# Final LayerNorm of a two-layer decoder step on rows of features, with later stores of x

### Which function is being tuned?

```python
def layer_norm(x, g, b):
    xf = x.astype(jnp.float32)
    mu = jnp.mean(xf, -1, keepdims=True)
    var = jnp.mean(jnp.square(xf - mu), -1, keepdims=True)
    return ((xf - mu) * lax.rsqrt(var + NORM_EPS) * g + b).astype(x.dtype)

def trunk_layer(x, ...):
    ...
    sub = (jax.nn.sigmoid(mg_pool) * b_pool + jax.nn.sigmoid(mg_attn) * b_attn) @ w_out
    r = DN_ALPHA * x + sub + jax.nn.sigmoid(x @ ple_gate) * (p_i @ ple_proj)
    return layer_norm(r, ln_g, ln_b), lat, k_rope, v_ext[:, -POOL_BUF:]
```

### What does the change do?

In the last layer the border's scheme runs to the end: shift, sums, squares and moments are made there too, and the gain and bias become scale and bias per partition in `affine`, with a third row of constants in LNC. The rows of the last chunk's upper half get them on VectorE. TensorE then turns the finished rows in MR, ScalarE copies the first 512 columns of every tile out of PSUM (and the second 512 of the first three tiles), VectorE the second 512 of the rest, and each half is stored by itself. The token statistics, the gain pass on GpSimd and the bias pass on VectorE are gone. Apart from that, the stores of x at the start of both layers are issued behind the first two copies out of PSUM and behind the landing of the third weight block.

```diff
 LAST = DEPTH - 1
-TAIL = "ABACBADCB"
+HALF_D = D_MODEL // 2
+TAIL = "BCDBCDBCD"
 POOL_WINDOWS = (2, 4, 8, 16)
...
         IDS = sb("IDS", [1, DEC * N_PAGES], I32)
-        LNR, LNC = sb("LNR", [4 * KD, P]), sb("LNC", [P, 2, 2, KD])
+        LNR, LNC = sb("LNR", [6 * KD, P]), sb("LNC", [P, 2, 3, KD])
         SEL = sb("SEL", [P, N_HEADS])
...
         QA, RV, DV = at("QA", 12 * ROW, [P, T]), at("RV", 13 * ROW, [P, T]), at("DV", 8 * ROW, [P, T])
-        D2 = at("D2", 34 * ROW, [P, WIDTHS[0]])
-        GB, BB = (nc.alloc_sbuf_tensor_at(n, [P, D_MODEL], F32, offset=X_AT + 2 * KD * ROW - 4096 * (j + 1)) for j, n in enumerate(("GB", "BB")))
+        D2 = at("D2", 14 * ROW, [P, WIDTHS[0]])
         YT = nc.alloc_sbuf_tensor_at("YT", [P, TT, D_MODEL], F32, offset=X_AT)
...
             for a, src in enumerate((lng, lnb)):
-                sp.dma_start(LNR[2 * KD * a:2 * KD * (a + 1), :], src[0:2, :].rearrange("r (k p) -> (r k) p", p=P)
+                sp.dma_start(LNR[3 * KD * a:3 * KD * (a + 1), :], src[:, :].rearrange("r (k p) -> (r k) p", p=P)
                              ).then_inc(ln_in, 16)
...
-            sp.wait_ge(i_done, 4 * DUOS * DEPTH)
-            sp.dma_start(GB[:], lng[DEPTH:DEPTH + 1, :].to_broadcast([P, D_MODEL])).then_inc(const_in, 16)
-            sp.dma_start(BB[:], lnb[DEPTH:DEPTH + 1, :].to_broadcast([P, D_MODEL])).then_inc(const_in, 16)
             for t in range(TT):
+                c0, n = tok(t)
+                sp.wait_ge(hn_done, TT + t + 1)
+                sp.dma_start(y_all[c0:c0 + n, 0:HALF_D], YT[0:n, t, 0:HALF_D]).then_inc(y_out, 16)
                 sp.wait_ge(ht_ready, t + 1)
-                c0, n = tok(t)
-                sp.dma_start(y_all[c0:c0 + n, :], YT[0:n, t, :]).then_inc(y_out, 16)
-            sp.wait_ge(y_out, 16 * (TT + DEPTH))
+                sp.dma_start(y_all[c0:c0 + n, HALF_D:], YT[0:n, t, HALF_D:]).then_inc(y_out, 16)
+            sp.wait_ge(y_out, 16 * (2 * TT + DEPTH))
             sp.wait_ge(lat_out[0], 160 * DEPTH + 1)
...
-            def gain(t):
-                n = tok(t)[1]
-                pool.wait_ge(const_in, 16 * 6)
-                pool.wait_ge(hn_done, TT + t + 1)
-                pool.tensor_tensor(YT[0:n, t, :], YT[0:n, t, :], GB[0:n, :], ALU.mult).then_inc(pool_done, 1)
...
                     split(l, s)
-                for c in range(2 if l < LAST else 0):
+                for c in range(2):
                     row = RR[:, 4:8, SPANS[c]]
...
                                        ALU.subtract).then_inc(pool_done, 1)
-            for t in range(TT):
-                gain(t)
...
-            nc.tensor.transpose(PS[:, 7, 448:448 + 4 * KD], LNR[:], IDENT[0:4 * KD, 0:4 * KD]).then_inc(xt_done, 1)
+            nc.tensor.transpose(PS[:, 7, 448:448 + 6 * KD], LNR[:], IDENT[0:6 * KD, 0:6 * KD]).then_inc(xt_done, 1)
             def moments(l, c):
...
                     c0, n = tok(t)
-                    if t % 3 == 0:
-                        pe.wait_ge(xc_ready, 6 * l + 2 * (t // 3) + 2)
-                    if TAIL[t] in TAIL[0:t]:
-                        pe.wait_ge(hn_done, TT + TAIL[0:t].rindex(TAIL[t]) + 1)
+                    pe.wait_ge(h_ready, KD * (3 * DEPTH + t // 3) + (KD if t < 6 else KD // 2))
+                    if t >= 6:
+                        pe.wait_ge(xl_ready, XREADY * DEPTH + KD // 2)
+                    if t < 3:
+                        pe.wait_ge(xc_ready, 6 * l + 2 * t + 2)
+                    else:
+                        pe.wait_ge(hn_done, TT + t - 2)
+                        pe.wait_ge(ht_ready, t - 2)
                     lo, hi, by = lat_slot(t)
...
                         last = nc.tensor.transpose(PS[0:n, lo + k // 4 * by, (k % 4) * P:(k % 4 + 1) * P],
-                                                   RR[:, k, c0:c0 + n], IDENT[:])
+                                                   MR[:, k, c0:c0 + n], IDENT[:])
                     last.then_inc(ln_tr, 1)
...
                         pe.wait_ge(given, 5 * DUOS * (l + 1))
-                    unit(l, B_J + m, rows(MH), rows(ML), between=shift if l < LAST and m == 1 else None, split_rows=m == 0)
-                def pair_turned(c):
-                    turned(3 * c - 3)
-                    turned(3 * c - 2)
+                    unit(l, B_J + m, rows(MH), rows(ML), between=shift if m == 1 else None, split_rows=m == 0)
                 for c in range(3):
-                    if l < LAST:
-                        between = (lambda: moments(l, c - 1)) if c >= 1 else None
-                    else:
-                        between = (lambda: pair_turned(c)) if c >= 1 else None
+                    between = (lambda: moments(l, c - 1)) if c >= 1 else None
                     chunk(l, B_J + KD - 2, rows(MH), rows(ML), c, SPANS, done=ck_done, between=between)
-                    if l == LAST and c == 1:
-                        turned(2)
                 if l == LAST:
-                    for t in range(5, TT):
+                    moments(l, 2)
+                    for t in range(TT):
                         turned(t)
...
+                latent(*LATENTS[0])
+                latent(*LATENTS[1])
+                landed(act, l, ROPE_UNIT, 1)
                 keep(0)
                 keep(1)
-                latent(*LATENTS[0])
                 keep(2)
+                products(act, l, ROPE_UNIT)
+                copy(thirds(T1[64:P, :]), bank_set(0, 0, 64)).then_inc(sg_ready, 1)
                 keep(3)
-                latent(*LATENTS[1])
                 keep(4)
                 keep(5)
-                products(act, l, ROPE_UNIT)
-                copy(thirds(T1[64:P, :]), bank_set(0, 0, 64)).then_inc(sg_ready, 1)
+                latent(*LATENTS[2])
                 keep(6)
                 keep(7)
-                latent(*LATENTS[2])
                 root(0)
...
                     act.dma_start(XF[:, m, :], SPILL_X[m]).then_inc(x_in[2 if m < 2 else 3], 16)
-                if l == LAST:
-                    for t in range(TT + 1):
-                        norm(1, t, lambda u, n: [YT[0:n, u, 0:D_MODEL // 2], YT[0:n, u, D_MODEL // 2:]],
-                             lambda u, n: [turned_rows(u, n)[:, 0, :], turned_rows(u, n)[:, 1, :]])
-                    continue
                 rests(DUOS - 1, 3)
...
                         affine(l + 1, c, k, MR[:, k, SPANS[c]])
+                    if l == LAST:
+                        return
                     act.wait_ge(h_ready, 3 * KD * (l + 1) + KD * c + 4 * h + 4)
...
+                def first_columns(t, both=False):
+                    n = tok(t)[1]
+                    act.wait_ge(ln_tr, t + 1)
+                    copy(YT[0:n, t, 0:HALF_D], turned_rows(t, n)[:, 0, :]).then_inc(hn_done, 1)
+                    if both:
+                        copy(YT[0:n, t, HALF_D:], turned_rows(t, n)[:, 1, :]).then_inc(ht_ready, 1)
+                if l == LAST:
+                    for t in range(3):
+                        first_columns(t, True)
                 high_half(1, 0)
...
                 high_half(1, 1)
+                if l == LAST:
+                    for t in range(3, 6):
+                        first_columns(t)
                 high_half(2, 0)
+                if l == LAST:
+                    for t in range(6, TT):
+                        first_columns(t)
+                    continue
                 high_half(2, 1)
...
                     dve.wait_ge(xt_done, 1)
-                    v.tensor_copy(LNC[:].rearrange("p a r k -> p (a r k)"), PS[:, 7, 448:448 + 4 * KD]
+                    v.tensor_copy(LNC[:].rearrange("p a r k -> p (a r k)"), PS[:, 7, 448:448 + 6 * KD]
                                   ).then_inc(lnc_ready, 1)
...
                 dve.wait_ge(r_in, 96 * (l + 1))
-                own = steps(KD + (5 if l < LAST else 0))
+                own = steps(KD + 5)
...
                     products(dve, l, B_J + m)
-                    if l < LAST and m >= 2:
+                    if m >= 2:
                         dve.wait_ge(sb_done, KD * l + m + 1)
...
                             with_x(n)
-                    if l == LAST:
-                        continue
...
-                    if l < LAST:
-                        dve.wait_ge(sb_done, KD * l + KD)
+                    dve.wait_ge(sb_done, KD * l + KD)
                     for n in range(2):
...
-                if l == LAST:
-                    def turned_wait(t):
-                        if t in (0, 3, 5):
-                            last_tiles((0, 3, 5).index(t))
-                        dve.wait_ge(ln_tr, t + 1)
-                    def bias(u):
-                        n = tok(u)[1]
-                        dve.wait_ge(const_in, 16 * 6)
-                        dve.wait_ge(pool_done, 2 * LAST + u + 3)
-                        v.tensor_tensor(YT[0:n, u, :], YT[0:n, u, :], BB[0:n, :], ALU.add).then_inc(ht_ready, 1)
-                    stats(1, turned_rows, turned_wait, bias)
-                    continue
...
```

(17 more changed lines are left out.)

### What did one profiled run look like?

The page is one execution under the profiler, slowest core; times in us unless marked ns, Lnnn a source line. Parts: engine busy times, 40 slices in busy tenths (PEclk is TensorE's granted clock), DMA queues, the critical chain, the costliest instruction groups (busy, mean ns, idle before and its releaser), DMA issues.

```text
span 1938.1 us, 32096 instructions
## 1 busy us (share of the span) xinstructions
PE 1851.3 (96%) x12727; PEld 1747.1 (90%) x12727; DVE 1107.4 (57%) x1766; ACT 669.6 (35%) x1175; POOL 712.7 (37%) x657
## 2 busy tenths in 40 slices
PE   6999999999999999999989999999999999999995
PEld 6999798988788999999978979989887999999994
DVE  6364566666247546659474546666622863565717
ACT  6222444445113333332152345444511323333203
POOL 3353333443126622216344333343412463121534
PEclk9999999999999999999989999999999999999998
DMA  7531420224741533245104141122475144233622
GB/s 266 180 104 52 161 68 25 67 82 164 258 138 44 170 136 109 95 142 210 37 24 153 44 173 43 49 67 64 144 239 195 35 148 153 88 117 131 236 66 88
DMA packets 109168, 230.77 MB, mean 119 GB/s; under 512 B 13686, under 2 KB 37542, under 8 KB 108364
## 3 DMA queue, kind: packets, MB, share of 16 engines
q1 hardware_dynamic: 73440, 135.43, 21.8%
q10 hardware_dynamic: 35580, 93.30, 13.3%
HBM read 173.44 MB, written 55.70 MB: 118 GB/s over the span
## 4 chain that ended last, share of the span: by engine, by line
PE 73%; DVE 11%; ACT 4%; issue 4%; POOL 3%; DMA 2%; ACTq 1%; DVEq 0%; SPq 0%; POOLq 0%; PEld 0%
PE PS L715 30%; PE PS L746 16%; PE PS L857 5%; PE PS L785 4%; PE PS L693 4%; DVE MX L1965 3%; PE PS L842 3%; PE PS L946 2%; DMA RAW<-in_wstream 2%; DVE PTL L1953 2%; ACT PB L1430 2%; PE PS L807 2%; ACT PTH L1204 1%; PE PS L877 1%; PE PS L818 1%
## 5 line engine op out<-in xcount | busy, mean ns | idle before, releaser
L582 POOL CAST WH<-RAW 128x512 fp32r<-128x512 f32 (+2 forms) x224 | 171.6, 766 | 579.1 <-DMA RAW<-in_wstream 578.7
L584 POOL TENSOR_TENSOR WL<-RAW,WH 128x512 fp32r<-128x512 f32 (+2 forms) x224 | 312.1, 1393 | 18.1
L621 POOL TENSOR_SCALAR PB<-PB,RC 128x128 f32<-128x128 f32 (+7 forms) x128 | 96.2, 751 | 306.7 <-DVE RC L1947 306.7
L656 POOL TENSOR_TENSOR WL<-BLK,WH 128x512 fp32r<-128x512 f32 x48 | 67.6, 1409 | 276.4 <-ACT WH L1204 276.4
L1430 ACT ACTIVATE PB<-PS,NB 128x128 f32<-128x128 f32 (+7 forms) x128 | 95.0, 743 | 158.0 <-DVE NB L1966 157.7
L785 PE MATMUL PS<-XH,WH 128*128 128x344 f32 x384 | 126.4, 329 | 2.2 <-DVE QRAW L1918 1.2
L785 PE MATMUL PS<-XH,WL 128*128 128x344 f32 x384 | 122.6, 319 | 0.0
L785 PE MATMUL PS<-XL,WH 128*128 128x344 f32 x384 | 122.6, 319 | 0.0
L715 PE MATMUL PS<-XH,WH 128*128 128x344 f32 x528 | 116.3, 329 | 1.9 <-ACT SGB L1472 1.2
L715 PE MATMUL PS<-XH,WL 128*128 128x344 f32 x528 | 113.2, 323 | 0.0
L715 PE MATMUL PS<-XL,WH 128*128 128x344 f32 x528 | 112.9, 322 | 0.0
(11 more groups left out here) (336 smaller groups left out, 5109.4 us busy)
## 6 DMA issues: line engine op xcount, KB each, us to landing
RAW<-in_wstream SPq DMA_DIRECT2D x172, 256.0 KB, 2.7
PAGES<-in_pages SPq DMA_DIRECT2D x128, 320.0 KB, 5.0
BLK<-in_wstream SPq DMA_DIRECT2D x64, 256.0 KB, 3.6
spill_p<-PST ACTq DMA_DIRECT2D x16, 516.0 KB, 3.8
spill_x<-MR ACTq DMA_DIRECT2D x16, 516.0 KB, 5.6
spill_g<-FST ACTq DMA_DIRECT2D x48, 172.0 KB, 1.8
MR<-spill_g ACTq DMA_DIRECT2D x16, 516.0 KB, 4.8
spill_u<-PUST ACTq DMA_DIRECT2D x16, 516.0 KB, 3.1
```

What stands on the lines that cost most here:

```text
L582: pool.tensor_copy(WH[:, slot, 0:size], RAW[:, slot, 0:size]).then_inc(cast_done, 1)
L584: pool.tensor_tensor(WL[:, slot, 0:size], RAW[:, slot, 0:size], f(WH[:, slot, 0:size]), ALU.subtract).then_inc(w_split[slot], 1)
L621: pool.tensor_scalar(PB[:, n % 2, 0:keys], PB[:, n % 2, 0:keys], RC[:, n:n + 1], 1.0, ALU.mult, ALU.mult).then_inc(nm_done, 1)
```

### How fast was the old version?

| | before |
|---|---|
| median of three, us | 1943.45 (1941.30 to 1944.63) |
| profiled execution, us | 1939.87, span 1938.1 |
| TensorE (PE) busy | 1851.3 us, 96% |
| VectorE (DVE) busy | 1107.4 us, 57% |
| ScalarE (ACT) busy | 669.6 us, 35% |
| GpSimd (POOL) busy | 712.7 us, 37% |
| granted TensorE clock, mean | 0.987 of full speed |
| chain of work that ended last | PE 73%, DVE 11%, ACT 4% |

### What was expected?

TensorE was taken to bound the last stage up to the final matmul. 5 us more before it, 0.8 more tail and 2.6 back from the stores made about 3 us slower: 1946 us, range 1938 to 1953.

### Did it help?

The edit hardly moved the run time (+0.34%).

| | before | after |
|---|---|---|
| median, us | 1943.23 | 1950.11 |
| ratio, 95% interval | | 1.0034 (1.0017 to 1.0050) |
| profiled execution's span, us | 1938.1 | 1948.8 |
| first matmul of the w_out stage to the end of the final one, us | 96.76 | 102.37 |
| end of the final matmul to the end of the span (the tail), us | 27.67 | 28.96 |

The median rose by 6.9 us. The two profiles lie 3.8 us apart already when the w_out stage begins, and the TensorE clock dipped at different places (from 500 to 600 us its mean was 0.98 before and 0.95 after), so the stages are compared by their own lengths: 124.43 us from the stage's first matmul to the end before, 131.33 after, 6.9 us more.

A forecast was written before the change was run, and what follows sets the result against it.

The forecast's parts named there:

- TensorE bounds the last stage up to the end of the final matmul: Last stage before the change: TensorE sets the time until the final matmul; 27.7 us on VectorE, ScalarE and last store follow.
- Transposes out, moments and shift in: Before the final matmul: 4.7 us of token transposes leave, 7.8 us moments and 1.8 us shift enter; it ends about 5 us later.
- The tail as at the border: Behind the final matmul: 18 us as at the layer border, 8 us behind them, 2.5 us store; 28.5 us where 27.7 stood.
- The stores give 2.6 us back: Layer border: storing x behind the third weight block's load, 6.43 us against 3.75 in the first layer, regains 2.6 us, nothing elsewhere.
- The sum: Whole kernel: 5 + 0.8 - 2.6, about 3 us slower, 1946 us.
- The strongest way to the other side: Tail: engines overlap better than at the border, ending 6 us sooner after the final matmul, 1939 us; chance of faster overall 0.28.

### Why was the prediction right in its mechanism and small in its terms?

The main cause of the slower time is TensorE work that moved ahead of the final matmul of the last stage: matmuls for the sums and squares of the LayerNorm went in, shorter transposes went out. The kernel went from 1943.23 to 1950.11 us, 1.0034 (1.0017 to 1.0050). From the stage's first matmul to the end of its final one the time grew by 5.6 us, from 96.76 to 102.37; the tail behind it grew by 1.3, from 27.67 to 28.96; and the later stores of x took about 3.5 us back at the border between the layers.

- *TensorE bounds the last stage up to the end of the final matmul.* This holds for the changed kernel. In the kernel before, the chain of waits left TensorE 3.6 us ahead of that point, and VectorE, busy without a gap, came to the last product only 3.1 us behind it. Along the chains TensorE's part grew by 9.2 us and the rest fell by 2.3; the sum is the same 6.9 us.
- *Transposes out, moments and shift in: 5 us forecast.* Right in kind, 0.6 us too small. In came 7.76 us of moments and 1.74 of shift (the forecast's three thirds of 1.94 us make 1.9 and not 1.8, but the third is narrower). The transposes that left were worth about 0.9 us each and not 0.95. TensorE also waits about 0.4 us for the last block of w_out, whose split on GpSimd took 1.30 and 2.18 us where it had taken 0.61 and 1.29, while VectorE now sums squares beside it. With the LayerNorm alone, and no later stores, the kernel took 1.0038 of the time before and the stretch was 102.36 us: the loss lies in this part whole. With one matmul for each sum instead of three, the stretch shrank by 5.2 us and the kernel to 1.0008. With 5.8 us of repeated matmuls put just before the end of the stretch it went to 1.0060, where the whole change beside it had 1.0026. The end follows the final matmul.
- *The tail as at the border, 28.5 us.* It measured 28.96, but its parts were off both ways, so that it came out this close is in part luck. The LayerNorm of the last two chunks took 16.6 us where 18 were forecast: VectorE's scaling of the second chunk took 3.43 us where it takes 4.92 at the border, beside GpSimd's splitting of weights, which is over by now. What stands behind it took 9.7 us and not 8: the token tiles are turned in groups of 24 transposes that took 4.41 and 4.28 us, against 2.78 for the first group, at a granted clock of 0.63 and 0.66 against 1.00, and the last affine stood behind ScalarE's copies. With that affine moved ahead of the copies the last copy ended 4 us sooner and the tail was 27.13 us, in a single run.
- *The stores give 2.6 us back.* Right in kind, too small. With the later stores alone the wait for the third weight block was gone and its matmuls began 2.95 us sooner. They also took 7.09 us in place of 8.85, at a granted clock of 1.00 in place of 0.81, which the forecast left out: 4.7 us in all, in the whole change 3.5. The kernel with these stores alone took 0.9984 of the time (0.9968 to 1.0000). They hid a part of the loss and caused none.
- *The sum.* About 3 us was forecast; by the measured terms it is 5.6 + 1.3 - 3.5 = 3.4 us. The two timings of the whole change, 1.0034 and 1.0026, are 6.6 and 5.1 us, and 3.4 us lies inside both intervals (from 1.0017 and from 1.0005). Whether the rest is more than the spread of executions stays open. The stated range, 1938 to 1953 us, was wide enough for a gain as well as a loss; it is the terms, and not the range, that speak for the prediction.
- *The strongest way to the other side,* an overlap that ends 6 us sooner behind the final matmul, did not come. VectorE is busy for 15.5 of the first 16.6 us of the tail, after it had stood idle for 5.3 us in front of the last product, because its program adds that product before it centres the second chunk; no run here changed that order.

The bias passes that went away had not been cheap: they were 17.4 of the 25.0 us for which VectorE was busy in the tail before, and 8.6 us of the chain. But centring, reciprocals and scaling of whole rows came into the tail in their place, and the statistics that replace the token statistics are matmuls, on the engine that sets the time.

### What carries over to other kernels?

A step that leaves VectorE or GpSimd for TensorE pays its full length where TensorE has no gaps: count first what goes in ahead of the last matmul, then what the tail really loses. A tail is a chain through several engines, so look at the order of each engine's program in it: one affine behind three copies cost 4 us here, and VectorE stood idle for 5.3 us in front of a late product that its program puts first. Stores that nobody waits for belong behind the loads that somebody waits for; here the wait cost 2.95 us and the slower matmuls behind it 1.8 more.

### What did the runs show of the hardware that was not expected?

The transposes of the tail slow down by the clock, not by their data. TensorE in the tail of the changed kernel, in windows: start and end, length, busy time, granted clock, DMA share, GB/s.

```profile
1924.40:1927.20 2.80, 2.78 (x25) 1.00 0.09 34
1927.20:1934.05 6.85, 0.00 (x1) 0.74 0.57 216
1934.05:1938.50 4.45, 4.41 (x24) 0.63 0.16 59
1938.50:1941.13 2.63, 0.00 (x0) 0.92 0.72 266
1941.13:1945.50 4.37, 4.28 (x24) 0.66 0.58 218
```

Executions of one kernel spread more than this change moved the time: 1937.6 to 1950.2 us over 25 runs of the kernel before, with mean granted clocks of 0.980 to 0.987. Single profiles are therefore best compared stage by stage.
